# Keys and values from raw x, with the scales in the weights and the norm at the eviction, in a decoder layer on eight cores

**Profile.** The page is one execution under the profiler, slowest core; times in us unless marked ns, Lnnn a source line. Parts: engine busy times, 40 slices in busy tenths (PEclk is TensorE's granted clock), DMA queues, the critical chain, the costliest instruction groups (busy, mean ns, idle before and its releaser), DMA issues.

```text
span 384.2 us, 5507 instructions; the slowest of 8 cores (378.4 to 384.2 us)
## 1 busy us (share of the span) xinstructions
PE 328.5 (85%) x1957; PEld 290.5 (76%) x1957; DVE 248.3 (65%) x450; ACT 165.4 (43%) x368; POOL 182.7 (48%) x145
## 2 busy tenths in 40 slices
PE   3408677996994969979699999999999999999995
PEld 1406445994883857868487898999999999999994
DVE  2388996388499593968949141489668664544644
ACT  4234434454654345445517443544434243342440
POOL 2384452329793947959188942695027340000001
PEclk9999988999896997989799999888888888888888
DMA  6995589968235334140001999999999999960001
GB/s 185 323 329 199 194 292 297 329 241 290 93 109 165 112 102 157 46 188 2 0 0 33 326 312 337 326 351 326 313 316 350 331 322 305 329 245 0 2 1 55
DMA packets 22490, 79.07 MB, mean 206 GB/s; under 512 B 2496, under 2 KB 3392, under 8 KB 22464
## 3 DMA queue, kind: packets, MB, share of 16 engines
q1 hardware_dynamic: 22464, 78.74, 61.8%
HBM read 78.20 MB, written 0.52 MB: 205 GB/s over the span
## 4 chain that ended last, share of the span: by engine, by line
PE 57%; DVE 21%; ACT 7%; issue 5%; POOL 5%; DMA 3%; SPq 0%; DVEq 0%; ACTq 0%
PE ps L1052 25%; PE ps L1277 9%; DVE tnorm L760 7%; DVE ring L838 7%; PE ps L1064 5%; PE ps L1027 4%; PE ps L1065 4%; PE ps L1066 4%; DMA x_own<-xo 3%; DVE modc L786 3%; POOL loss_lo L481 2%; DVE act_lo L767 2%; ACT sq L526 2%; POOL later L488 1%; PE ps L1288 1%
## 5 line engine op out<-in xcount | busy, mean ns | idle before, releaser
L1052 PEld LDWEIGHTS ps<-h,ring 128*128 128x128 f32 x672 | 93.0, 221 | 1.7
L1052 PE MATMUL ps<-h,ring 128*128 128x130 f32 x672 | 93.1, 307 | 0.0
L1064 PE MATMUL ps<-wkv_hi,act_hi 128*128 128x512 f32 x128 | 57.9, 453 | 28.7 <-DVE act_lo L767 15.6
L838 DVE SCALAR_TENSOR_TENSOR ring<-ring,c_row 128x1024 f32<-128x1024 f32 x40 | 62.2, 1578 | 9.4 <-DMA ring<-w 5.6
L1064 PEld LDWEIGHTS ps<-wkv_hi,act_hi 128*128 128x128 f32 x128 | 27.4, 214 | 38.0 <-DVE act_lo L767 16.5
L1065 PE MATMUL ps<-wkv_lo,act_hi 128*128 128x512 f32 x128 | 55.6, 434 | 0.0
L1066 PE MATMUL ps<-wkv_hi,act_lo 128*128 128x512 f32 x128 | 55.0, 430 | 0.0
L966 DVE SCALAR_TENSOR_TENSOR cgate<-ps,params,cgate 128x128 f32<-128x128 f32 x44 | 15.4, 350 | 37.6 <-ACT cgate L715 36.8
L715 ACT ACTIVATE cgate<-ps,params 128x128 f32<-128x128 f32 x22 | 10.0, 456 | 60.3 <-PE ps L1052 57.4
L465 POOL TENSOR_TENSOR wkv_lo<-ring,wkv_hi 128x1024 fp32r<-128x1024 f32 x8 | 20.6, 2574 | 28.8 <-ACT wkv_hi L563 28.8
L334 POOL TENSOR_TENSOR out_rows<-out_rows,x_rows 128x256 f32<-128x256 f32 x2 | 1.6, 816 | 68.0 <-DVE out_rows L1004 68.0
(11 more groups left out here) (147 smaller groups left out, 627.9 us busy)
## 6 DMA issues: line engine op xcount, KB each, us to landing
ring<-w SPq DMA_DIRECT2D x134, 512.0 KB, 12.3
w_query<-w SPq DMA_DIRECT2D x4, 512.0 KB, 10.0
x_odd<-xb SPq DMA_DIRECT2D x4, 512.0 KB, 4.4
x_later<-xb SPq DMA_DIRECT2D x2, 512.0 KB, 4.9
x_own<-xo SPq DMA_DIRECT2D x1, 584.0 KB, 10.6
tables<-tab SPq DMA_DIRECT2D x1, 519.0 KB, 14.1
x_first<-xb SPq DMA_DIRECT2D x1, 512.0 KB, 7.2
gate_b<-g2b SPq DMA_DIRECT2D x1, 512.0 KB, 6.1
```

Source lines behind the costliest of these rows:

```text
L838: v_.scalar_tensor_tensor(out=src, in0=src, scalar=1.0, in1=c_row[:, :], op0=ALU.mult, op1=ALU.mult, accum_out=mod_sum[:, n:n + 1]).then_i ...
L1052: mm = t_.matmul(dst, raw(chunk, k), moving(k), start=(k == 0), stop=(k == KT - 1))
L1064: t_.matmul(dst, hi, wkv_hi[:, k, cols], start=(k == 0), stop=False)
```

**Timings so far.**

| what | value |
|---|---|
| measured time, median of 3 runs | 367.42 us (367.18 to 370.7) |
| span of the profiled execution, its slowest core | 384.2 us (cores 378.4 to 384.2) |
| busy: PE, VectorE, ScalarE, GpSimd | 328.5, 248.3, 165.4, 182.7 us |
| the same from 120 to 200 us, as shares | 87%, 72%, 46%, 67% |
| DMA from 10 to 30 us and from 120 to 180 us | 320 to 333 GB/s and 100 to 132 GB/s |
| granted TensorE clock: 120 to 200 us, 200 to 240 us, 240 us to the end | 0.83 to 0.91, 1.00, 0.82 of full speed |

**Reference program.**

```python
h = modulate(rmsnorm(x, norm1_g[l]), shift1, scale1)          # h * (1 + scale) + shift
proj = jnp.einsum('bsd,de->bse', h, w_in[l])                  # D = 1024, S = 1024
u, q, k, v = jnp.split(proj, [D_POOL, D_POOL + D_ATTN, D_POOL + 2 * D_ATTN], axis=-1)
y_pool = pool_mixer(u, pool_w[l], pool_b[l], pool_scale[l])
qh = rmsnorm(to_heads(q), q_norm_g[l]); kh = rmsnorm(to_heads(k), k_norm_g[l]); vh = to_heads(v)
# stick-breaking attention, per head of 64
z = jnp.einsum('bhqd,bhkd->bhqk', q_blk, k) * inv_sqrt_d
log_beta = jax.nn.log_sigmoid(z)
log_1m = jnp.where(causal, jax.nn.log_sigmoid(-z), 0.0)
later = lax.cumsum(log_1m, axis=3, reverse=True) - log_1m
a = jnp.exp(jnp.where(causal, log_beta + later, -jnp.inf))
# ... o = a @ v, head norm, out projection, gated residual, then norm, ConvFFN (1024 -> 2 x 2816 -> 1024)
```

**Change tried.** Keys and values are no longer made from the normed and modulated x. The raw x is split in high and low parts; the gain of each feature (`norm1_g * (1 + scale1)`) is multiplied into the weights as they are split (`wk_high`, `wk_low`, `wv_high`, `wv_low`); the token's `rstd` and the row `shift1 @ w` (`shift_b`) are put in when PSUM is evicted (`key_rows`, `value_rows`). The token's `rstd` comes from a second copy of x with tokens on the partitions (`xr`, 512 KB a block), squared and summed on ScalarE. Scale chunks of `ada_w` are read first, and the keys of five blocks are made feature tile by feature tile as their weights come. The loop then holds the keys and values of later blocks, in other places; the low parts of the losses move from GpSimd to VectorE, and pooling, the out projection's first half and the sums of the gate vector take other places. The small ring has 5 slots for 8, and the output weights are asked for after the keys and values of block 7, now made in iteration 5 and not in iteration 6.

```diff
-    s = []
-    for k in range(KT):
-        s += [("kv", k), ("ada", k), ("ada", KT + k)]
...
+    s = [("ada", 0), ("wk", 0), ("ada", 1), ("x", 1), ("x", 2), ("wk", 1), ("ada", 2), ("x", 3), ("ada", 3), ("x", 4),
+         ("wk", 2), ("ada", 4), ("ada", 5), ("wk", 3), ("ada", 6), ("ada", 7)]
+    s += [("ada", 8), ("q", 0), ("ada", 9), ("ada", 10), ("q", 1), ("ada", 11), ("ada", 12), ("q", 2), ("ada", 13),
+          ("xr", 0), ("ada", 14), ("q", 3), ("ada", 15), ("xr", 1),
+          ("xr", 2), ("xr", 3)]
+    s += [("wv", 0), ("wv", 1), ("wv", 2), ("wv", 3)] + [("u", g) for g in range(GROUPS)]
+    s += [("xr", 4)]
+    for b in range(1, NB):
+        if b + 4 < NB:
+            s.append(("x", b + 4))
+        s += [("ada", n) for n in SUMS_IN[b]]
+        if b + 4 < NB:
+            s.append(("xr", b + 4))
...
-RING0 = 8
...
+RING0 = 5
...
+            def wk_high(k):
+                act.wait_ge(*arrived(("wk", k // 2)))
+                act.wait_ge(s_gain, k + 1)
+                a_.activation(wk_hi[:, k, :], half_of("wk", k), ACT.Identity, scale=gain[:, k:k + 1]).then_inc(s_wkhi, 1)
...
+            def row_rstd(b):
+                act.wait_ge(*arrived(("xr", b)))
+                a_.activation(raw(("xr", b)), raw(("xr", b)), ACT.Square, accum_out=xss[:, b:b + 1]).then_inc(s_xsq, 1)
+                act.wait_ge(s_xsq, b + 1)
+                a_.activation(rstd_x[:, b:b + 1], xss[:, b:b + 1], ACT.Ln, bias=EPS, scale=1.0 / D).then_inc(s_rstdln, 1)
+                act.wait_ge(s_rstdln, b + 1)
+                a_.activation(rstd_x[:, b:b + 1], rstd_x[:, b:b + 1], ACT.Exp, scale=-0.5).then_inc(s_rstdx, 1)
...
-            def modulated_x(b):
-                dve.wait_ge(s_t1, b)
-                dve.wait_ge(s_mod, FIRST_SUMS)
-                for k in range(KT):
-                    n = KT * SHIFT1 + k
-                    ins = v_.tensor_scalar(tnorm[:, k, :], tnorm[:, k, :], gain[:, k:k + 1], modc[:, n:n + 1], ALU.mult,
-                                           ALU.add)
-                ins.then_inc(s_t3, 1)
-            def low(b):
-                dve.wait_ge(s_hi, split(b))
-                dve.wait_ge(s_v, b - 1)
-                v_.tensor_tensor(act_lo[b % 2][:, :, :], tnorm[:, :, :], act_hi[b % 2][:, :, :].bitcast(F32),
-                                 ALU.subtract).then_inc(s_lo, 1)
...
+            def wk_low(k):
+                dve.wait_ge(s_wkhi, k + 1)
+                v_.scalar_tensor_tensor(out=wk_lo[:, k, :], in0=half_of("wk", k), scalar=gain[:, k:k + 1],
+                                        in1=wk_hi[:, k, :].bitcast(F32), op0=ALU.mult,
+                                        op1=ALU.subtract).then_inc(s_wklo, 1)
...
+            def x_low(b):
+                dve.wait_ge(s_xhi, b + 1)
+                src, hi, lo = x_cols(b)
+                v_.tensor_tensor(lo, src, hi.bitcast(F32), ALU.subtract).then_inc(s_xlo, 1)
...
+            def shift_product(kind, k):
...
+                    ins = v_.tensor_scalar(shift_sum[:, :], half_of(kind, k), modc[:, n:n + 1], None, ALU.mult)
+                else:
+                    dve.wait_ge(s_shsum, first + k)
+                    ins = v_.scalar_tensor_tensor(out=shift_sum[:, :], in0=half_of(kind, k), scalar=modc[:, n:n + 1],
+                                                  in1=shift_sum[:, :], op0=ALU.mult, op1=ALU.add)
+                ins.then_inc(s_shsum, 1)
+            def key_rows(b):
+                dve.wait_ge(s_k, b + 1)
+                dve.wait_ge(s_rstdx, b + 1)
+                dve.wait_ge(s_shb, 1)
...
+            def loss_low(b):
+                for g in range(NU):
+                    dve.wait_ge(s_losshi, NU * b + g + 1)
+                    v_.tensor_tensor(loss_lo[:, uc(g)], loss[:, uc(g)], loss_hi[:, uc(g)].bitcast(F32),
+                                     ALU.subtract).then_inc(s_losslo, 1)
...
+            dve.wait_ge(s_crow, 1)
...
+            gain_of(0)
+            wk_low(0)
+            x_low(0)
+            ada_sum(1)
+            gain_of(1)
+            wk_low(1)
+            x_low(1)
+            x_low(2)
+            ada_sum(2)
+            gain_of(2)
+            wk_low(2)
+            x_low(3)
+            ada_sum(3)
...
+            v_.tensor_tensor(h_own[:, :, :], x_own[:, :, :], bc(rstd_own[:, :], [P, KT, OWN], 1),
+                             ALU.mult).then_inc(s_ownnorm, 1)
+            for k in range(4, KT):
+                ada_sum(k)
+                gain_of(k)
+                wk_low(k)
...
-            modulated_x(2)
+            for k in range(4):
+                wv_low(k)
...
+                magnitudes(b)
                 losses(b)
+                loss_low(b)
                 if b == 0:
-                    low(2)
-                sums = SUMS_FOR[b + 1] if b + 1 < NB else ()
-                for n in sums[:1]:
+                    for k in range(4, KT):
+                        wv_low(k)
+                    key_sums(1)
+                    key_norm(1)
+                    key_rows(2)
+                    key_rows(3)
+                    for k in range(KT):
+                        shift_product("wv", k)
+                    later_low(0)
+                    value_rows(0)
+                    key_rows(4)
+                    key_sums(2)
+                    key_norm(2)
+                    continue
+                sums = SUMS_IN[b]
+                if b in (1, 2):
+                    value_rows(2 * b - 1)
+                elif b + 2 < NB:
+                    key_rows(b + 2)
+                if b + 4 < NB:
+                    x_low(b + 4)
+                ada_sum(sums[0])
+                if b + 1 < NB:
+                    later_low(b)
+                if b + 2 < NB:
+                    value_rows(2 * b if b < 3 else b + 2)
+                    key_sums(b + 2)
+                for n in sums[1:-1]:
                     ada_sum(n)
-                if 1 <= b < NB - 1:
-                    key_sums(b + 1)
-                    key_norm(b + 1)
-                if 1 <= b < NB - 2:
-                    modulated_x(b + 2)
-                for n in sums[1:]:
-                    ada_sum(n)
-                if 1 <= b < NB - 2:
-                    low(b + 2)
+                if b + 2 < NB:
+                    key_norm(b + 2)
+                ada_sum(sums[-1])
...
-            def kv_products(b, k, half):
-                dst, cols = kv_ps(b, half), slice(512 * half, 512 * half + 512)
-                hi, lo = act_hi[b % 2][:, k, :], act_lo[b % 2][:, k, :]
-                t_.matmul(dst, hi, wkv_hi[:, k, cols], start=(k == 0), stop=False)
-                t_.matmul(dst, hi, wkv_lo[:, k, cols], start=False, stop=False)
-                return t_.matmul(dst, lo, wkv_hi[:, k, cols], start=False, stop=(k == KT - 1))
+            def products(b, k, dst, w_hi, w_lo):
+                hi, lo = x_hi[b % XBUFS][:, k, :], x_lo[b % XBUFS][:, k, :]
+                t_.matmul(dst, hi, w_hi[:, k, :], start=(k == 0), stop=False)
+                t_.matmul(dst, hi, w_lo[:, k, :], start=False, stop=False)
+                return t_.matmul(dst, lo, w_hi[:, k, :], start=False, stop=(k == KT - 1))
...
+            own_mean_squares()
+            for b in range(3):
+                keys(b, range(2, 3))
+            keys(3, range(0, 3))
+            for b in range(4):
+                keys(b, range(3, 4))
+            keys(4, range(0, 4))
+            for k in range(4, KT):
+                for b in range(EARLY):
+                    keys(b, range(k, k + 1))
             for k in range(KT):
...
             pe.wait_ge(s_qpad, 4)
             scores(0)
-            for g in range(SCORES0_AT, GROUPS):
+            values(0, range(KT))
+            exponents(0)
+            pe.wait_ge(s_kev, 4)
+            for g in range(GROUPS):
                 pooled_input(g)
-            for k in range(V1_LATE, KT):
-                block1_values(k)
+            shift_row(1)
             turn_keys(1)
-            exponents(0)
-            keys(2, range(K2_AT))
             for b in range(1, NB):
+                outputs(b - 1)
                 if b + 1 < NB:
-                    keys(b + 1, range(K2_AT if b == 1 else 0, KT))
-                if b == NB - 1:
+                    turn_keys(b + 1)
+                if b in (1, 2):
+                    values(2 * b - 1, range(KT))
+                    values(2 * b, range(0, 3))
+                    exponents(b)
+                    values(2 * b, range(3, KT))
+                elif b + 2 < NB:
+                    keys(b + 2, range(KT))
+                    values(b + 2, range(0, 3))
+                    exponents(b)
+                    values(b + 2, range(3, KT))
...
```

More of the change, by code:

```diff
@@ L46 @@
 CH = 1024
+HALF = 512
 UNIT_HEADS = ((0, 3), (3, 6), (6, 8))
@@ L114, with hybrid_layer @@
 STREAM = weight_stream()
-RING0 = 8
+ROWS_IN = ("x", "xr")
+RING0 = 5
 RING1 = 16
-def hybrid_layer(nc, w, xb, xo, first, par, tab, g2b, pw, out):
+def hybrid_layer(nc, w, cb, xb, xr, xo, first, par, tab, tab2, g2b, pw, out):
```

(119 more changed lines are left out.)

607 lines of the change are left out of this document (273 added, 334 removed).

**Effect.** The kernel now needs 2.0% more time.

The changed kernel takes 378.44 us (median of four executions, 374.26 to 392.82), the kernel before 367.3 us (366.69 to 370.7). The ratio is 1.0196, with a 95% interval of 1.0161 to 1.023: 2% slower, some 7 us. The ratios here leave out executions in which the granted TensorE clock of one die fell, which is why the median lies above 1.0196 times the one before.

A forecast was written before the change was run, and what follows sets the result against it. No engine was taken as full; TensorE's waits for split x bound the loop. Scores of block 1 at 94 us, five iterations to 189, some 37 more to 226: 20 to 21 us of measured time saved, 347 us, range 337 to 360.

The forecast's parts named there:

- The feed-forward stage: The stage after attention: unchanged by the edit, to start near 226 us, 22 us sooner than its 248.8 us before.
- The opening: Work before the loop, sums and weight splits: first scores near 68 us, scores of block 1 about 94, against 96.6 before.
- tail of the attention part: Block 6, block 7 and the projection, after the five iterations end at 189 us: some 37 us, up to the feed-forward stage.
- The loop: Attention iterations: splitting x blocks ahead ends TensorE's wait, so five iterations of about 19 us each, for 22.1 before.
- VectorE's round: VectorE's work per loop iteration, loss to exponents to low parts to key sums: put at 18 to 19 us.
- The term between them: Opening, from first scores near 68 us to scores of block 1 about 94 us, with values 0, shift sums and pooling weights.
- the slots of the small ring: Opening: values 0, their shift sums and pooling weights wait for a ring of five, holding block 1's scores until about 94 us.
- The way to the other side: Ring starves opening until scores 1 near 105 us, iterations stay 22 us, denser stage at lower clock: 373 us; slower, chance 0.05.
- its 22 us: How much sooner the feed-forward stage was to start, near 226 us for 248.8; counted as 20 to 21 us of measured time.

**Why the prediction was wrong.**

It said 347 us, faster with a chance of 0.9. The kernel took 1.0196 times the 367.3 us of the kernel before, some 374 us. Two things failed. The feed-forward stage, which was to start sooner and stay as it was, grew by 9.8 us, and that made the kernel slower. The opening and the tail of the attention part were each put some 12 us too short, and that left almost nothing of the forecast gain: without the collision the kernel would still only have been level with the one before, and the forecast still wrong.

**The main cause of the 2%: GpSimd and VectorE met at the head of the feed-forward stage.** The prediction held that this stage starts sooner and does not change. It starts 2.2 us sooner, and then changes: GpSimd's sums for the gate vector (1.89 us for a 128x1024 product, 1.27 us for a 128x512 one) begin, on six of eight cores, within 1.3 us of VectorE's first operation for h2, the stage's normed and modulated input. Then h2 operations of 0.35 us take 1.4 to 2.0 us, TensorE waits up to 2.5 us for a piece and runs at half clock after it (granted 0.50 from 252.0 to 259.5 us), and on the slowest core the stretch from the first up product to the first down product takes 21.0 us where it took 11.2. With the second quarter of those sums held until h2 was ready, and nothing else altered, the ratio to the kernel before went from 1.0196 (1.0161 to 1.023) to 0.9997 (0.9968 to 1.0026). The change did not alter either piece of work. It moved them against each other: on the four cores of the kernel before that ran at full clock the same sums start 2.1 to 3.5 us after h2 begins, and there it is GpSimd that waits (3.84 us for 1.89). That distance was luck and not design: in another profiled execution of the kernel before, four of its eight cores had the same collision, with 16.0 to 16.9 us for the stretch where the other four took 12.8.

The Trainium skill, "SBUF — State Buffer", section "Who interferes with whom", says that a VectorE instruction with two SBUF inputs contends with a GpSimd instruction that reads SBUF, and that the order of issue decides which of the two blocks. By that rule each h2 operation, with two inputs in SBUF, can be made to wait for a whole GpSimd sum. The trace agrees on the blocking: 2.03 us for an operation beside a sum of 1.89 us. On who wins it shows both outcomes for the same order of issue: GpSimd 0.02 us ahead of the next VectorE operation held it up on core 5 of the changed kernel, and 0.03 us ahead of it on core 2 waited 4.51 us for a sum of 1.89. What decides there stayed open.

**The loop was forecast rightly.** Splitting raw x blocks ahead was to take TensorE's wait for the low part of x away and leave iterations of about 19 us. From block 1 to block 6 five of them take 92.0 us, 18.4 us each, for 21.6 us in the kernel before, and the waits of 3 to 5 us for that split are gone. What TensorE still waits for in an iteration is the normed keys from VectorE, 0.6 to 2.4 us, which fits the forecast that VectorE's round sets the pace.

**The opening was mis-sized by 11 us.** Scores of block 1 were put at 94 us; they start at 105.5, and in the kernel before at 97.1. Scores of block 0 missed by little (71.6 for 68). The term between them did: 26 us forecast, 33.9 measured. It holds 24 products for the values of block 0, with a stall of 4.8 us for their weights' low parts and half clock in the twelve behind it (granted 0.50), 11.4 us for the pooling products, and the shift row. The forecast laid the time on the slots of the small ring; with the gate sums held back and the value shift row cut to an eighth the kernel gained about 1.8 us, and with the pooling weights' slots freed early as well the scores of block 1 still began at 101 to 105 us. What is left is the order of TensorE's own work, which this change put in front of them. That is read from the traces; an order that brings these scores forward wasn't tried.

**The tail was mis-sized by 12 us.** From the scores of block 6 to the feed-forward stage 37 us were forecast and 48.8 measured; the kernel before takes 43.4. The weights of the out projection are asked for behind modulation chunks whose slots VectorE lets go only at 203 us, so TensorE stands 4.5 us for them, with the exponents of block 6 queued behind. Asked for ahead of the last two such chunks, with the gate sums held back too, the stretch took 45.9 us, and the kernel 0.9874 (0.9773 to 0.9974) of the time before. The rest reads as an error of the sum, though no run isolates it: with all keys and values made by iteration 5, iterations 6 and 7 have only the projection to fill the chain from scores to losses to exponents, and iteration 6 still lasts 18.2 us on that core with its weights in time. The kernel before makes 48 products of keys and values in its iteration 6 and takes 18.4 us, so making them earlier saved little there.

**The way to the other side was half seen.** It had scores of block 1 near 105 us, as they came, but joined to iterations of 22 us and a lower clock over the stage; neither happened. Behind the collision the clock in the feed-forward stage of the changed kernel is 0.99 of full speed. That this path ended at 373 us, close to the 374 measured, is chance. Late scores of block 1 alone did not make the kernel slower: with the gate sums held it is level with the kernel before, scores of block 1 still at 103 to 107 us. It named no collision.

In sum: the first up product (the start of the feed-forward stage) was forecast at 226 us and came at 246.3, 11.5 us from the opening, 11.8 us from the tail, less 3 us from a faster loop. The collision then added 9.8 us. The prediction also turned its 22 us (22.8 by its own figures) into 20 to 21 us of measured time, because the profile spanned 384.2 us. That length came from the clock in the stage behind: at full clock the kernel before starts the feed-forward stage at nearly the same time, 248.4 us for 248.8.

**What to carry to other kernels.**

When a change moves one stream of work in time, list what runs beside each short dependent chain after the move, on engines that the edit does not name: a background sum on GpSimd that is free on one core can hold VectorE for 7 us on the next, and here one wait that kept it behind the chain removed this on all eight cores. Work that is made early also leaves a place where it may have run for free; look at what then fills the chain that it covered. And before a stage of one profile is taken as a baseline, read its granted clock: here the span of one kernel was 364.6 us at full clock and 384.2 us at 0.81.

**What the runs showed of the hardware.**

The collision has two outcomes, and each keeps its form until one of the two engines is through. On core 7 of the kernel before, GpSimd at 249.65 us waited until VectorE's row of operations had ended (3.84 us for 1.89). On core 5 of the changed kernel, GpSimd at 246.03 us held VectorE up beside each of its six sums, with one h2 operation of 0.9 to 2.0 us for each.

In three profiled executions, two of the kernel before and one of the changed kernel, 24 cores in all, the outcome goes with the distance between GpSimd's first sum of that quarter and VectorE's first h2 operation. VectorE was held up on all ten cores where GpSimd began between 2.1 us ahead of h2 and 1.3 us after it. GpSimd waited on all 14 where it began 1.6 to 3.5 us after it. These are counts from traces; no run stepped through the distance, and the reason for the border between them is open.

So cores that run the same program differ: 11.2 us for the stretch on core 1 of the changed kernel, 21.0 us on core 5, and spans of 356.0 and 372.5 us, where the kernel before has 359.5 to 364.6 us on four cores.
